# Joints between blocks: row sums on VectorE, split weights regrouped, rotary keys from unsplit fp32

### Which function is being tuned?

```python
def rms_norm(x, g):
    y = xf * lax.rsqrt(jnp.mean(xf * xf, axis=-1, keepdims=True) + EPS)
    return (y * g.astype(jnp.float32)).astype(x.dtype)
...
x = x + rms_norm(out, g[1])
f, fb = conv_ffn(rms_norm(x, g[2]), ...)
x = x + rms_norm(f, g[3])
if l == N_A - 1:
    c, kr = shared_kv(x, pos, P['kv_in_g'], P['w_dkv'], P['kv_norm_g'])
...
def shared_kv(x, pos, kv_in_g, w_dkv, kv_norm_g):
    kv = rms_norm(x, kv_in_g) @ w_dkv
    c = rms_norm(kv[..., :KV_LORA], kv_norm_g)
    kr = rope(kv[..., KV_LORA:], pos)
```

### Which lines change?

The squares are summed by VectorE after the last tile (three wide additions and one narrow one, a split of a chunk between the first two) and no longer by GpSimd; ScalarE makes the hi parts of two tiles' worth of work ahead of their squares. `block_end` splits three chunks ahead of the last evacuation in place of four, and the order of later splits follows. `keep_warm` has 40 matmuls in place of 24. The four chunks of the rotary keys are scaled by ScalarE into plain fp32 and multiplied with x in 16 fp32 matmuls, in place of 48 fp32r matmuls on split operands, so that VectorE's split of them becomes a one-column memset. The row sum of the latent norm moves one group later, and the FFN's first pairs take more splits ahead of the convolution.

```diff
-HI_AFTER = {5: 6, 6: 7, 10: 8, 12: 9}
-LO_AFTER = {1: 5, 7: 6, 8: 7}
+HI_AFTER = {1: 5, 7: 6, 9: 7, 13: 8}
+LO_AFTER = {1: 4, 3: 5, 7: 6, 9: 7}
...
-            row_pairs(0, N_X1)
...
             def block_end(b, n_f, acc_done, split_c):
...
-                    for e in range(AHEAD, 5):
+                    for e in range(AHEAD, 4):
...
-                    act.activation(f[:, j, :], x[:, j, :], ACT.Square)\
-                        .then_inc(s.sq_done if j == KT - 1 else s.sq_tile, 1)
+                    if j % 2:
+                        square(j - 1)
+                        square(j)
...
             def split_by_rows(c, base, e=None):
                 dve.wait_ge(s.hi_ready, c + 1)
+                if C_DKV + 8 <= c < C_DQ:
+                    dve.memset(spare[:, c % 4:c % 4 + 1], 0.0).then_inc(s.lo_ready, 1)
+                    return
...
             def block_end(b, n_f, c_last, take, split_c):
...
                     split_c(2)
-                    split_c(3)
                 dve.wait_ge(s.chunk_used, c_last + 1)
                 evac(take(1))
                 if split_c:
-                    split_c(4)
+                    split_c(3)
...
                 block_sum(b, base_f, each)
-                split_c(8)
-                split_c(9)
-                dve.wait_ge(s.row_pair, 7 * (b + 1))
-                dve.tensor_tensor(ssum[:, :], f[:, 0, :], f[:, 1, :], ALU.add).then_inc(s.sum_ready, 1)
-                split_c(10)
-                split_c(11)
+                early = (8, 9, 10) if last == 12 else (8, 9, 10, 11, 12, 13)
+                for e in early[:-1]:
+                    split_c(e)
+                dve.wait_ge(s.sq_done, n + 1)
+                rows_add(f[:, 0:8, :], f[:, 8:16, :])
+                split_c(early[-1])
+                row_sums(f[:, 0:8, :])
+                for e in range(early[-1] + 1, last):
+                    split_c(e)
...
                 if sec == 0:
...
                     split(c0 + 13)
+                    split(c0 + 14)
                     conv(0)
-                    split(c0 + 14)
                     split(c0 + 15)
...
-                for k in range(24):
+                for k in range(40):
...
-            group(C_DKV + 8, 4, G_DKV + 2, xnh, xnl, xn(XN_KV), tiles=1, between=lambda: row_sum(N_X2), free=G_DKV)
+            for q in range(4):
...
+                for k in range(4):
+                    last = pe.matmul(acc[0][:, 0:T], hi_whole[:, c % SPLIT, k, 0:P], x[:, 4 * q + k, :],
+                                     start=q + k == 0, stop=q + k == 6)
```

More of the change, by code:

```diff
@@ L164, in build @@
         hi = sb("hi", [P, SPLIT, 4, 256], F32R)
+        hi_whole = sb("hi_whole", [P, SPLIT, 4, 256], F32, hi_at)
         lo_at = at[0]
@@ L178, in build @@
         warm = sb("warm", [P, 1], F32)
+        spare = sb("spare", [P, 4], F32)
         rg_at = at[0]
@@ L310, in build @@
         s.row_step = sem("row_step")
-        s.row_pair = sem("row_pair")
         s.sum_ready = sem("sum_ready")
@@ L719, in ffn @@
                             .then_inc(s.tail_saved, 1)
[L721 to L731, removed]
             squares(0, G_RGO)
-            row_pairs(0, N_X1)
             ffn(0, CS_FFN0, 8)
             squares(1, G_DKV - KT // 2)
-            row_pairs(1, N_X2)
             pool.wait_ge(s.chunk_used, C_UQ)
@@ L754, in _ @@
             squares(2, G_MO)
-            row_pairs(2, N_X3)
             ffn(1, CS_FFN1, 32)
@@ L801, in split_by_rows @@
                 n = split_width(c)
+                whole = C_DKV + 8 <= c < C_DQ
                 for k in range(4):
-                    last = act.activation(high_at(c, e)[:, k, 0:n], raw[:, c % RAW, k, 0:n], ACT.Copy,
+                    dst = hi_whole[:, c % SPLIT, k, 0:n] if whole else high_at(c, e)[:, k, 0:n]
+                    last = act.activation(dst, raw[:, c % RAW, k, 0:n], ACT.Copy,
                                           scale=PT[:, base + k:base + k + 1])
@@ L853, in block_end, with block_ramp, square @@
                 act.activation(sq_last[:, 1, :], f[:, KT - 1, :], ACT.Square).then_inc(s.sq_done, 1)
-            def block_ramp(n, base, xt, split_c):
-                split_c(5)
+            def block_ramp(n, base, xt, split_c, last=12):
+                def square(j):
+                    act.activation(f[:, j, :], x[:, j, :], ACT.Square)\
+                        .then_inc(s.sq_done if j == KT - 1 else s.sq_tile, 1)
+                split_c(4)
                 for j in range(KT):
@@ L864, in block_ramp @@
                     ins.then_inc(s.xn_hi, 1)
-                    act.activation(f[:, j, :], x[:, j, :], ACT.Square)\
-                        .then_inc(s.sq_done if j == KT - 1 else s.sq_tile, 1)
+                    if j % 2:
+                        square(j - 1)
+                        square(j)
                     if j in HI_AFTER:
                         split_c(HI_AFTER[j])
-                split_c(10)
-                split_c(11)
+                for e in range(9, last):
+                    split_c(e)
             act.dma_start(kc[:, :], I["consts"]).then_inc(s.const_in, 16)
@@ L958, in pair @@
                             split(c0 + 4 + c, off=i * 8)
-                    for c in ahead[0:2]:
+                    for c in ahead:
                         split(c)
@@ L963, in pair @@
                         act.activation(ge[:, m, :], cv[:, m, :], ACT.Gelu_apprx_tanh).then_inc(s.gelu_done, 1)
-                    for c in ahead[2:] if ahead else range(c0 + 8, c0 + 12):
-                        split(c, off=0 if ahead else i * 8)
+                    if not ahead:
+                        for c in range(c0 + 8 if lead else c0 + 10, c0 + 12):
+                            split(c, off=i * 8)
                     high_pair(us, i * 2 + (16 * sec + h0), i * 2)
@@ L969, in section @@
                     pair(0, lead=False, ahead=range(c0 + 12, c0 + 16))
+                    for c in range(c0 + 16, c0 + 18):
+                        split(c)
                     pair(1, lead=False)
@@ L993, in _ @@
             root(N_F0, D)
-            block_ramp(N_X2, None, 32, lambda e: split_by_rows(C_DKV + e, latent_base(C_DKV + e), e))
+            block_ramp(N_X2, None, 32, lambda e: split_by_rows(C_DKV + e, latent_base(C_DKV + e), e if e < 12 else None), last=16)
             root(N_X2, D)
-            for c in range(C_DQ, C_DQ + 4):
-                split_by_rows(c, latent_base(c))
             act.wait_ge(s.acc_read, 2 * G_DKV + 4)
@@ L1418, in block_end @@
                 if split_c:
-                    for e in range(AHEAD):
-                        split_c(e)
+                    split_c(0)
+                    split_c(1)
                 dve.wait_ge(s.half_done, b + 1)
@@ L1458, in block_sum @@
                             update(j)
-                    if p < KT // 2 - 1:
+                    if 0 < p < KT // 2 - 1:
                         scale(p + 1)
@@ L1462, in block_sum, with block_ramp @@
                         each(j)
-            def block_ramp(b, n, base_f, base, xn0, split_c):
+                    if p == 0:
+                        scale(1)
+            def block_ramp(b, n, base_f, base, xn0, split_c, last=12):
                 def each(j):
@@ L1517, in pair @@
                     gate_out(i, acc[acc_g:acc_g + 2])
+                    if not lead:
+                        split(c0 + 8, off=off)
+                        split(c0 + 9, off=off)
                     conv(i)
-                    for c in range(4):
+                    for c in range(0 if lead else 2, 4):
                         split(c0 + 8 + c, off=off)
@@ L1575, in _ @@
             block_ramp(1, N_X2, PT_NORM + 3 * KT, None, XN_KV,
-                       lambda e: split_by_rows(C_DKV + e, latent_base(C_DKV + e), e))
+                       lambda e: split_by_rows(C_DKV + e, latent_base(C_DKV + e), e if e < 12 else None), last=16)
             def copies(g, dst, c_last, scale=True, banks=None):
@@ L1817, in group @@
                 for q in range(n):
-                    if between and q == 2:
-                        between()
                     ready(q)
@@ L1823, in group @@
                     for m in range(tiles):
+                        if between and q == 2 and m:
+                            between()
                         for k in range(4):
@@ L1993, in _ @@
             first_pair(C_DKV, G_DKV, XN_KV)
-            group(C_DKV + 8, 4, G_DKV + 2, xnh, xnl, xn(XN_KV), tiles=1, between=lambda: row_sum(N_X2), free=G_DKV)
+            pe.wait_ge(s.acc_read, 2 * G_DKV)
+            for q in range(4):
+                c = C_DKV + 8 + q
+                pe.wait_ge(s.hi_ready, c + 1)
+                pe.wait_ge(s.lo_ready, c + 1)
+                for k in range(4):
+                    last = pe.matmul(acc[0][:, 0:T], hi_whole[:, c % SPLIT, k, 0:P], x[:, 4 * q + k, :],
+                                     start=q + k == 0, stop=q + k == 6)
+                last.then_inc(s.chunk_used, 1)
             def turn_key():
```

(3 more changed lines are left out.)

### Where does the old version spend its time?

One profiled execution on the slowest core, in us unless ns is written; L12 is line 12 of the kernel. 1 busy time (PEld: TensorE's weight loads), 2 busy tenths in 40 slices (PEclk: granted clock), 3 DMA queues, 4 the chain that ended last, 5 costly groups with the idle time before them and its releaser, 6 DMA issues.

```text
span 2562.3 us, 53902 instructions
## 1 busy us (share of the span) xinstructions
PE 2458.0 (96%) x20255; PEld 2387.2 (93%) x20255; DVE 1600.3 (62%) x2710; ACT 1107.4 (43%) x1567; POOL 230.8 (9%) x352
## 2 busy tenths in 40 slices
PE   6999999999999999999788999999999999999998
PEld 5999989999999999999786767989999999999997
DVE  4888577664566556665864446476664666456655
ACT  4378444443344334444542334353443444334434
POOL 1010121000000000002132300220000000000011
PEclk9999999999999999999999999999999999999999
DMA  6554644655565556555444622545555565555552
GB/s 219 165 173 146 199 154 135 190 180 183 170 194 177 185 170 191 180 181 172 117 129 133 214 68 75 181 132 165 185 181 182 174 188 175 186 173 189 180 182 78
DMA packets 428659, 425.80 MB, mean 166 GB/s; under 512 B 29116, under 2 KB 416276, under 8 KB 428264
## 3 DMA queue, kind: packets, MB, share of 16 engines
q1 hardware_dynamic: 422872, 413.53, 51.5%
q0 software_dynamic: 5248, 8.16, 1.0%
q10 hardware_dynamic: 432, 2.66, 0.3%
HBM read 420.86 MB, written 3.95 MB: 166 GB/s over the span
## 4 chain that ended last, share of the span: by engine, by line
PE 85%; DVE 9%; ACT 3%; issue 2%; SPq 0%; DMA 0%; ACTq 0%; DVEq 0%; POOL 0%
PE acc L1803 26%; PE acc L1804 25%; PE acc L1805 25%; DVE lo L1171 3%; PE acc L2112 1%; DVE x L1447 1%; ACT hi L792 1%; PE mis L2130 1%; PE mis L2208 1%; PE mis L2159 1%; PE mis L2207 1%; DVE lo_ahead L1171 1%; SPq L557 0%; DVE f L1442 0%; DVE lo_ahead L1179 0%
## 5 line engine op out<-in xcount | busy, mean ns | idle before, releaser
L1171 DVE TENSOR_TENSOR lo<-raw,hi 128x1024 fp32r<-128x1024 f32 x724 | 876.7, 1228 | 769.7 <-ACT hi L792 768.7
L792 ACT ACTIVATE hi<-raw 128x1024 fp32r<-128x1024 f32 x724 | 756.8, 1058 | 816.0 <-PE acc L1805 809.4
L1803 PE MATMUL acc<-xnh,hi 128*128 128x264 f32 x3568 | 1021.6, 286 | 23.7 <-DVE lo L1171 14.3
L1805 PE MATMUL acc<-xnh,lo 128*128 128x264 f32 x3568 | 1016.9, 285 | 0.0
L1804 PE MATMUL acc<-xnl,hi 128*128 128x264 f32 x3568 | 1015.7, 285 | 0.0
L1803 PEld LDWEIGHTS acc<-xnh,hi 128*128 128x128 f32 x3568 | 677.2, 190 | 26.0 <-issue 15.6
L1804 PEld LDWEIGHTS acc<-xnl,hi 128*128 128x128 f32 x3568 | 678.0, 190 | 0.5
L1805 PEld LDWEIGHTS acc<-xnh,lo 128*128 128x128 f32 x3568 | 675.7, 189 | 0.0
L1803 PE MATMUL acc<-hh,hi 128*128 128x264 f32 x2048 | 581.4, 284 | 0.0
L1805 PE MATMUL acc<-hh,lo 128*128 128x264 f32 x2048 | 580.7, 284 | 0.0
L1804 PE MATMUL acc<-hl,hi 128*128 128x264 f32 x2048 | 580.0, 283 | 0.0
(11 more groups left out here) (341 smaller groups left out, 2134.3 us busy)
## 6 DMA issues: line engine op xcount, KB each, us to landing
raw<-in_w_ffn_g SPq DMA_DIRECT2D x192, 512.0 KB, 4.5
raw<-in_w_ffn_u SPq DMA_DIRECT2D x192, 512.0 KB, 4.0
raw<-in_w_ffn_d SPq DMA_DIRECT2D x192, 512.0 KB, 4.2
raw<-in_w_rg_in SPq DMA_DIRECT2D x64, 512.0 KB, 5.3
raw<-in_w_rg_o SPq DMA_DIRECT2D x32, 512.0 KB, 4.6
raw<-in_w_mla_o SPq DMA_DIRECT2D x32, 512.0 KB, 3.4
cpage_h<-in_cache_kv_latent SPq DMA_DIRECT2D x48, 256.0 KB, 4.8
raw<-in_w_dkv SPq DMA_DIRECT2D x8, 512.0 KB, 3.7
```

The source lines that it names most:

```text
L792: act.activation(high_at(c, e)[:, :, 0:n], raw[:, c % RAW, :, 0:n], ACT.Copy).then_inc(s.hi_ready, 1)
L1171: dve.tensor_tensor(low_at(c, e)[:, :, 0:n], raw[:, c % RAW, :, 0:n], high_at(c, e)[:, :, 0:n].bitcast(F32), ALU.subtract).then_inc(s.lo_r ...
L1803: pe.matmul(out, wh, xh, start=start, stop=False)
L1805: return pe.matmul(out, wl, xh, start=False, stop=stop)
```

### How fast was the old version?

| what | before |
|---|---|
| median of 3 runs | 2566.1 us (2565.02 to 2566.55) |
| profiled execution, its time / its span | 2564.02 us / 2562.3 us |
| TensorE busy | 2458.0 us (96%) |
| VectorE busy | 1600.3 us (62%) |
| ScalarE busy | 1107.4 us (43%) |
| GpSimd busy | 230.8 us (9%) |
| chain that ended last | PE 85%, DVE 9%, ACT 3%, issue 2% |

### Did it help?

The kernel needs nearly the same time, 0.45% less.

| what | before | after |
|---|---|---|
| median of 5 runs, measured side by side | 2565.0 us (2564.3 to 2566.6) | 2554.3 us (2553.0 to 2556.5) |
| ratio, 95% interval | | 0.9955 (0.9944 to 0.9966) |
| span of the profiled execution | 2562.3 us | 2551.5 us |
| GpSimd busy | 230.8 us | 202.9 us |
| VectorE busy | 1600.3 us | 1586.5 us |

The kernel became 10.7 us faster, where 25 us were forecast. Measured side by side again, on another occasion, the two took 2558.3 us and 2565.9 us, a ratio of 0.9965 (0.9948 to 0.9982).

What follows compares the result with a forecast made beforehand. TensorE was taken to bound the kernel almost everywhere, VectorE the three joints. Two FFN joints at 9 us each and the keys' joint at 7 us made 25 us, so 2541 us, between 2531 and 2553 us.

Steps and rivals of the forecast that it cites:

- the 18 us forecast: At the two FFN joints: 9 us each, from the ramp and the wait for a split chunk, less new waiting.
- 7 us were to be gained: Keys' joint: ramp 7 us, earlier evacuation 1.5 us, key splits spared, less the later latent row sum: 7 us in all.
- 3 us for each FFN: Behind each FFN joint's ramp: about 3 us gained from TensorE's wait of 3.2 us for a split chunk.
- seven additions at 1.08 us each: In each joint's ramp: GpSimd's pairwise additions stretch VectorE's updates of x, costing about 7 us, which go.
- the floor of 23 us: FFN joint's ramp: after the 7 us gain, its floor is TensorE's own 192 matmuls at 0.12 us, 23 us.
- 9 us forecast: Each FFN joint: 7 us from the ramp, about 3 us from the wait, less 1 us of new split waiting.
- as forecast (1.5 us): Ahead of the keys' joint: the earlier evacuation gives 1.5 us.
- the saved splits of the key chunks: Keys' joint: fp32 keys are no gain on TensorE (7.4 us against 5.8 us) but spare VectorE about 5 us.
- the forecast 7 us for its ramp: Keys' joint: the ramp gives 7 us, by the same count of GpSimd's additions as at the FFN joints.
- the late row sum: Slower case, each joint: late wide additions delay row sum and splits, 5 us beyond the ramp's gain, 2581 us; slower 0.04.
- an unsized part off for a later row sum there: Keys' joint: the later row sum of the latents takes some gain back, with no size of its own, leaving 7 us.
- a fuller ramp and 16 more filling matmuls: At the joints: they take away some of TensorE's slow matmuls (0.22 us against 0.12 us); fillers about 1.9 us, gain unsized.

### Why was the prediction right and wrong?

The direction was right and the size was not: 25 us were forecast, with 2531 us as the low and 2553 us as the high end of the range, and 10.7 us came (2554.3 us against 2565.0 us). Cut at the same instructions, the two profiles show where: the two FFN joints gave 17.0 us of the 18 us forecast, the joint ahead of the latent keys lost 2.8 us where 7 us were to be gained, and stretches that the forecast left out took 3.3 us more. Most of what is missing is thus lost at the keys' joint (9.8 us).

**The main cause of the gain** is the order of work behind the first row sum of each FFN: three more weight chunks are split ahead of the first two convolutions (one and two), so that TensorE no longer stands still for 3.2 us, and its granted clock doesn't fall to half behind that pause. With this order alone undone the kernel took 2570.8 us, slower than the kernel before at 2567.8 us; the stretches behind the row sums of the two FFNs were 6.1 us and 7.2 us longer than with it. The forecast put this at 3 us for each FFN, the length of the wait, and left out the slower matmuls behind it. From 426 to 430 us the kernel before worked without a gap at a granted clock of 0.50, the new one at 1.00. The row of the kernel before (stretch, length, TensorE busy and its matmuls, granted clock, DMA):

```profile
426.00:430.00 4.00, 4.00 (x20) 0.50 0.93 284
```

Behind the pause 24 matmuls came every 0.22 us in place of 0.12 us. That is 2.4 us, and the waits for split chunks fell from 3.7 us to 0.8 us: 5.3 us by this estimate, where the change gained 5.5 us and 5.4 us in these stretches. This term was sized too small.

**The second cause is GpSimd off the ramp (the tile-by-tile start of a block), as forecast, but at less than half the size.** The forecast counted seven additions at 1.08 us each, 7 us a joint. The mechanism is shown: with the additions back on GpSimd two updates of x took 1.95 us again in place of 0.90 us. VectorE did finish its last low part 6.2 us earlier (27.2 us behind the ramp's first reciprocal, against 33.4 us). But the reciprocal that ends the ramp's norm came only 3.1 us earlier, and putting the additions back cost 3.2 us at each FFN joint and 3.0 us at the keys. Behind VectorE's last tile TensorE still had a backlog of its own (11.6 us to the sum's matmul, against 8.5 us before): from 386 to 402 us it was busy throughout at full granted clock. One part of the change also puts that matmul half a chunk later, 12 matmuls or 1.4 us by an estimate at 0.12 us each; its share was not isolated. The step that failed is taking VectorE's saving as the joint's saving, although the floor of 23 us for TensorE's 192 matmuls was named.

The Trainium skill (SBUF — State Buffer, Who interferes with whom) says that a VectorE instruction with two inputs in SBUF contends with a GpSimd instruction that reads SBUF. The trace agrees: the update of x reads f and x, and takes 1.95 us for two beside a 1.35 us addition, 0.90 us without one.

The two misses of an FFN joint, in the ramp and in the wait behind it, cancelled, and that the sum came out near the forecast is luck: 3.05 + 5.46 = 8.5 us measured at the first, 9 us forecast.

**The keys' joint is where the forecast broke.** It was to give 7 us. The evacuation ahead of it (the last tiles read out of PSUM) came 2.1 us earlier, as forecast (1.5 us), but the joint behind that was 4.9 us longer than before, 137.8 us against 132.9 us. The forecast took the saved splits of the key chunks as a gain of about 5 us on VectorE. That step failed, as they freed nothing that VectorE could use: the next chunks, of the queries, take over the buffer slots of the key chunks and can't be rounded until TensorE has used these. VectorE stood idle for 4.4 us, then split a query chunk, and only behind it, with another split between, added up the row sum. The sum came at 1258.0 us, though the last tile was done near 1242 us, and all that hangs on it (keys, latents, query norm) came later. With the row sum moved ahead of the query splits, and its matmul between the key chunks, the joint took 132.7 us: these 5.1 us are shown to be the order, not the work. Five profiles with the late sum and no additions on GpSimd, the kernel after among them, lie between 137.1 us and 138.7 us. The fp32 matmuls were not the cause: with split fp32r keys back the joint took 137.1 us, where the unchanged kernel took 137.8 us and 137.2 us. Even with the better order the joint is no shorter than before (132.7 us against 132.9 us), so the forecast 7 us for its ramp were lost as well. The trace shows where one more delay lies: the reciprocal of x still began 46.5 us behind the ramp's start, against 41.0 us before, since ScalarE's square root of the sum stands behind four query splits and began at 1258.9 us, with TensorE's matmul of the sum run at 1253.0 us. What moving the square root would give was not measured.

The prediction had named the late row sum as the way to a slower time, for all joints. It happened at one of the three, with a loss of about the size named there (5 us), but the slots that caused it were not named, and the forecast's sum took only an unsized part off for a later row sum there.

**Fillers.** The forecast expected a fuller ramp and 16 more filling matmuls (matmuls whose result nobody uses) to win back some of the slow matmuls of the ramp, and gave no number for it. With 24 fillers in place of 40 the ramp took the same 39.8 us at full granted clock, and the kernel 2558.9 us beside 2558.3 us: the fuller ramp is enough. With the additions back on GpSimd, and 40 fillers, the clock stayed at 1.00 too, and the ramp took 42.96 us, about as before the change (42.83 us). So the clock in the ramp was not what the gain there came from.

**What was in no term** is the attention part, which the change doesn't touch: it took 2.3 us more in the profile after, and the start of the kernel 1.0 us more. The same code took 332.1 us and 335.2 us there, at a granted clock of 0.97 and 0.88 in one stretch of 50 us, so a difference of this size can come without any change. But all seven profiles of the kernel after and of kernels made from it were longer than the only one of the kernel before, in the attention part (332.1 to 340.8 us against 329.8 us) and up to the first joint (361.7 to 364.3 us against 360.7 us). Whether the change lengthens these parts stays open.

### What carries over to other kernels?

Size a freed engine by the next thing that it can do: if that still waits for a buffer slot, the saving turns into idle time, and any small sum queued behind it comes late for everyone who needs it. Put a reduction on which a whole chain hangs ahead of splits that wait for slots, on every engine that takes part in it. Price a wait of TensorE with the slow matmuls behind it, not by its own length, and judge a local change by cutting both traces at the same instructions, since the rest of a long kernel can move by several us by itself.

### What did the runs show of the hardware?

- VectorE's update of x with two inputs in SBUF went from 0.90 us to 1.95 us for two where a 1.35 us GpSimd addition ran beside it, and was 0.90 us everywhere once those were gone.
- An unsplit fp32 matmul of 128x264 came every 0.43 us (16 in 6.9 us at full granted clock), against 0.12 us for one in fp32r. Three fp32r matmuls for one product are thus 0.36 us. Over the keys' joint the two forms could not be told apart: 137.8 us and 137.2 us unsplit, 137.1 us split.
- The granted clock behind pauses isn't the same in each execution. The kernel after, profiled twice, had 0.97 and 0.88 from 1500 to 1550 us with the same 47.53 us of TensorE busy, and took 332.1 us and 335.2 us through the attention part. The Trainium skill (TensorE: Matmul & The Clock Gate, What's actually happening) says that the point at which the clock changes varies from run to run of the same kernel. These two profiles agree with that.
